# Output weights of a hybrid decoder layer: four casting loads against early memory-to-memory casts and one plain load

**Profile.** One profiled execution on the slowest core, in us unless ns is written; L12 is line 12 of the kernel. 1 busy time (PEld: TensorE's weight loads), 2 busy tenths in 40 slices (PEclk: granted clock), 3 DMA queues, 4 the chain that ended last, 5 costly groups with the idle time before them and its releaser, 6 DMA issues.

```text
span 781.6 us, 14161 instructions; the slowest of 8 cores (763.7 to 781.6 us)
## 1 busy us (share of the span) xinstructions
PE 675.1 (86%) x4464; PEld 355.2 (45%) x4464; DVE 407.9 (52%) x966; ACT 357.8 (46%) x676; POOL 175.7 (22%) x217
## 2 busy tenths in 40 slices
PE   1699799989998998878965638998999999999895
PEld 0256455545554555444433314554444444444442
DVE  3205755798589768747163205753455422332356
ACT  0233446565657565832573404454534455545400
POOL 8001322246235514543163002100210000000000
PEclk9879999999999999999997959999999999999988
DMA  9994698279928991999989999525932240011131
GB/s 105 155 184 89 82 146 128 66 109 113 197 57 130 145 181 20 162 170 145 166 128 234 179 167 147 109 90 172 144 56 84 79 162 1 30 53 28 55 135 81
DMA packets 67719, 91.48 MB, mean 117 GB/s; under 512 B 6848, under 2 KB 58176, under 8 KB 66624
## 3 DMA queue, kind: packets, MB, share of 16 engines
q0 software_dynamic: 59008, 58.46, 53.3%
q1 hardware_dynamic: 8640, 32.12, 12.1%
HBM read 133.30 MB, written 14.68 MB: 189 GB/s over the span
## 4 chain that ended last, share of the span: by engine, by line
PE 66%; DMA 13%; DVE 9%; issue 5%; ACT 3%; POOL 3%; DVEq 0%; ACTq 0%; POOLq 0%; SPq 0%
PE ps L591 17%; PE ps L801 15%; DMA arena<-w_in 10%; PE ps L585 8%; PE ps L758 5%; PE ps L602 3%; DMA arena<-pos 3%; PE ps L724 3%; PE ps L722 3%; PE ps L677 1%; POOL arena L1322 1%; DVE arena L1066 1%; DVE arena L1065 1%; PE ps L689 1%; POOL arena L1361 1%
## 5 line engine op out<-in xcount | busy, mean ns | idle before, releaser
L591 PE MATMUL ps<-arena 128*128 128x512 bf16 x896 | 256.6, 399 | 35.7 <-DMA arena<-xT 16.2
L966 ACT ACTIVATE arena<-ps 128x512 bf16<-128x512 f32 (+1 forms) x176 | 100.3, 577 | 111.2 <-PE ps L724 53.7
L801 PE MATMUL ps<-arena 128*128 128x512 bf16 x512 | 129.2, 386 | 0.8 <-ACT arena L973 0.8
L591 PEld LDWEIGHTS ps<-arena 128*128 128x128 bf16 x896 | 82.5, 102 | 92.9 <-issue 51.9
L585 PE MATMUL ps<-arena 128*128 128x512 bf16 x384 | 94.6, 391 | 18.4 <-DMA arena<-w_in 17.7
L1322 POOL DMA_DIRECT2D arena<-w_in x43 | 38.8, 903 | 181.4 <-PE ps L591 119.7
L758 PE MATMUL ps<-arena 128*128 128x129 bf16 x672 | 67.8, 223 | 7.6 <-ACT arena L966 5.5
L801 PEld LDWEIGHTS ps<-arena 128*128 128x128 bf16 x512 | 46.1, 99 | 49.1 <-issue 9.6
L1361 POOL TENSOR_TENSOR arena<-arena 128x512 bf16<-128x512 f32 x32 | 40.6, 1268 | 117.3 <-DVE arena L1066 117.3
L758 PEld LDWEIGHTS ps<-arena 128*128 128x128 bf16 x672 | 46.6, 99 | 41.7 <-issue 22.7
L862 ACT ACTIVATE arena<-ps 128x512 bf16<-128x512 f32 x64 | 37.6, 595 | 61.0 <-PE ps L585 50.1
(11 more groups left out here) (150 smaller groups left out, 923.0 us busy)
## 6 DMA issues: line engine op xcount, KB each, us to landing
arena<-w_in POOLq DMA_DIRECT2D x39, 1024.0 KB, 12.8
arena<-x SPq DMA_DIRECT2D x16, 512.0 KB, 3.6
y<-arena SPq DMA_DIRECT2D x16, 512.0 KB, 2.6
arena<-xT POOLq DMA_DIRECT2D x7, 1024.0 KB, 18.8
catm_s<-arena SPq DMA_DIRECT2D x4, 1024.0 KB, 7.1
arena<-w_out POOLq DMA_DIRECT2D x4, 1024.0 KB, 30.4
arena<-catm_s SPq DMA_DIRECT2D x4, 1024.0 KB, 6.6
trig_s<-arena SPq DMA_DIRECT2D x4, 512.0 KB, 7.0
```

What stands on the lines that cost most here:

```text
L591: mm = pe.matmul(ps[b][:], WR[sl][:, kc, cs], X[xslot(kind, j)[1]][:, kc, :], start=kc == 0, stop=kc == 7)
L801: mm = pe.matmul(ps[b][:], src, WO[:, kc, half * 512:(half + 1) * 512], start=kc == 0, stop=kc == 15)
L966: act.activation(out=E[:, idx % 4, lo:hi], in_=ps[BANK["s", idx]][:, lo:hi], func=AF.Exp, scale=SC128).then_inc(*bank.freed(("s", idx)))
```

**Timings so far.**

- profiled execution: 783.19 us, span 781.6 us on the slowest core (cores: 763.7 to 781.6)
- TensorE busy: 675.1 us (86%)
- chain that ended last: PE 66%, DMA 13%, DVE 9%, issue 5%, POOL 3%
- software queue (GpSimd's loads): 58.46 MB, 53.3% of the span
- TensorE's granted clock, 410-430, 430-450, 450-470 us: 0.74, 0.94, 0.54
- DMA share, 170-190, 190-210, 210-230 us (tile two): 0.90, 1.09, 0.51
- DMA share, 250-270, 270-290, 290-310 us (tile three): 0.87, 1.12, 0.19
- TensorE's waits for a DMA, 168-316 us: none listed

**Computes.**

```python
proj = x @ w_in                                   # (2048, 1024) @ (1024, 5120) per core
x_m, z_m, q_a, k_a, v_a, z_a, q_c, z_c = _split_cols(proj, IN_SPLITS)
x_conv = silu(causal_conv(x_m)); q_m, k_m, v_m = blockdiag(...)
out_m = (norm(mlstm_chunkwise(q_m, k_m, v_m, gates)) + skip * x_conv) * silu(z_m)   # width 1024
out_a = moba_attention(rotary(q_a), rotary(k_a), v_a) * silu(z_a)                   # width 512
out_c = memory_attention(q_c, mem, w_mem_kv) * silu(z_c)                            # width 512
mixed = concatenate([out_m, out_a, out_c], -1) @ w_out                              # (2048, 2048) @ (2048, 1024)
y = layer_norm(ALPHA * x + mixed, ln_g, ln_b)
```

**Change tried.** The float32 output weights are cast by eight DMAs from memory to a bf16 buffer in memory, four during the second tile of the first stage and four during the third, all issued by GpSimd. At the place where GpSimd issued the four casting loads, SyncE now issues one load of 4 MB without a cast, after the same waits and one for the eighth cast.

```diff
         for c in range(8):
             fill += tile("zm", c, j)
             if j < 3 and c % 2 == 1:
                 fill.append((0, ("trv", j + 1, c // 2)))
+            if j in (1, 2) and c % 2 == 0:
+                fill.append((0, ("castwo", 4 * j - 4 + c // 2)))
...
+    wob_d = nc.dram_tensor("wob_s", [P, 16, 1024], BF16, kind="Internal").ap()
...
# TensorE, output()
-                        w.wait_ge(*d_wo[3])
+                        w.wait_ge(*d_wo["w"])
...
# GpSimd
-                    elif kind == "ldwo":
-                        w.wait_ge(*d_cats[3])
-                        w.wait_ge(*hn[3, 3, 3])
-                        w.wait_ge(*bank.is_free(("tr", 3, 3)))
-                        for q4 in range(4):
-                            load(d_wo, (q4,), WO[:, 4 * q4:4 * q4 + 4, :], w_out_v[:, 4 * q4:4 * q4 + 4, :])
+                    elif kind == "castwo":
+                        load(d_wos, a, wob_d[:, 2 * a[0]:2 * a[0] + 2, :], w_out_v[:, 2 * a[0]:2 * a[0] + 2, :])
...
# SyncE
+                    if kind == "ldwo":
+                        w.wait_ge(*d_cats[3])
+                        w.wait_ge(*hn[3, 3, 3])
+                        w.wait_ge(*bank.is_free(("tr", 3, 3)))
+                        w.wait_ge(*d_wos[7])
+                        sp.dma_start(out=WO, in_=wob_d).then_inc(*d_wo.inc("w"))
```

More of the change, by code:

```diff
@@ L454, in build_nc @@
         d_mem, d_wo, d_ln = sig("d_mem", 16), sig("d_wo", 16), sig("d_ln", 16)
+        d_wos = sig("d_wos", 16)
         d_cats, d_catl = sig("d_cats", 16), [sig("d_catl%d" % k, 16) for k in range(2)]
@@ L1480, in _ @@
                     kind, a = ev[0], ev[1:]
-                    if kind == "tra":
+                    if kind == "ldwo":
[4 more added lines that the diff above has]
+                        sp.dma_start(out=WO, in_=wob_d).then_inc(*d_wo.inc("w"))
+                    elif kind == "tra":
                         spill_trig(*a)
```

**Estimate beforehand.** The prediction took TensorE to bound the kernel. It summed 7 (stall) + 15 (weight wait) + 3 (clock) - 2 (added casts) = 23 us gained, giving 760 us, range 749 to 774 us.

**Outcome.** New time over old: 1.0196, so slower.

The changed kernel takes 796.54 us (median, 794.64 to 798.42) against 779.74 to 783.39 us in three runs of the kernel before: ratio of the means 1.0196, interval 1.0148 to 1.0244. It is slower by about 15 us; the forecast was 760 us. Runs in which one die ran at a lower clock (the one of 839.26 us among them) are left out of every comparison; for one experiment, the load in sixteen pieces, this leaves two runs.

The account below looks back on a forecast made before the run.

Parts of the forecast that it names:

- The step that failed: Tiles two and three: eight added casts find idle queue time and TensorE waits for no load there; cost 2 us.
- The price of a cast: Software queue, tiles two and three: 7.1 us per MB, so 3.6 us per half-megabyte piece, 14 us per tile.
- The counter-case: Memory-to-memory casts at half rate hold up projection weights behind them, half unhidden: costs 29 us, ends near 787 us.
- The GpSimd stall: GpSimd's spill wait and four load issues stall rotary additions, VectorE and TensorE: 7.2 us removed nearly whole, counted as 7.
- The weight behind the output weights: Weight load queued behind four casting loads: of TensorE's 17.4 us wait 0 to 5 stay, 15 counted as gained.
- The plain load itself: On SyncE's hardware queue: needs about 12 us and has over 40 before the first output matmul.
- The clock: Over the two TensorE waits the clock no longer drops (0.74 and 0.54), returning about 3 us.

**Why the prediction was wrong.**

**The main cause.** The eight casts stand in GpSimd's queue ahead of projection weights that TensorE needs as soon as they land. The casts alone, with the old loading of the output weights, took the kernel from 780.8 to 810.7 us. Moving the four casts of a tile, and nothing else, behind that tile's last weight load took the changed kernel from 796.5 to 775.3 us, and the waits for weights in these tiles from 16.8 to 26.2 us on the eight cores to 2.4 to 5.0. The move also took the casts into a stretch in which the DMA engines had been idle; whether the order in the queue or the busy engines count for more, no run separates.

**The step that failed: "the queue has idle time there and TensorE waits for no load in these tiles; I count 2 us".** The idle time was in the tile, but not where the casts were put. Before the change the DMA engines were 90 to 109% busy in the first part of tile two (170 to 210 us) and 51% busy in the 20 us after it; the casts were issued in the first part. The absence of a wait meant that the weights came in time, not that they had time to spare: with the casts ahead, a weight issued at the same moment as before landed after 36.1 us in place of 19.2, and TensorE waited. The cost was 30 us, not 2.

**The price of a cast was too low.** The estimate of 3.6 us per piece came from the queue's mean over the whole kernel, which is that of casts from memory to the chip. With little else in the queue a cast from memory to memory took 4.9 us per half megabyte, so 20 us per tile in place of 14. Over the 80 us of tile two the engines had been 76% busy before the change, so idle for about 19 us: by these figures four casts at the estimated price would have fitted there, and at the measured one they do not quite. Even behind the last weight load they delayed the next tile's weights, and 2.4 to 5.0 us of waits stayed.

**The way it could fail was named, at nearly the right price.** The counter-case was casts that run at half the estimated rate and hold up the projection weights behind them, for 29 us, ending near 787 us. The casts did hold those weights up, at about three quarters of the estimated rate, and cost 30 us. That the price came so near is partly luck: the rate was better than assumed and less of the time was hidden. The time ended 9.5 us above 787 because the gains on the other side were smaller, as follows. Whether casts at the full estimated rate would have cost less, no run shows.

**The GpSimd stall: right.** TensorE's wait of 7.2 us through GpSimd and VectorE was to go nearly whole; it fell to at most 0.6 us on the eight cores once GpSimd no longer waited for the spill and issued four loads.

**The weight behind the output weights: mostly wrong.** On the core of the profile before, TensorE waited 17.4 us for it, of which 0 to 5 were expected to stay and 15 were counted as gained. The wait was 12.7 to 17.4 us on the eight cores before and 8.8 to 12.4 after: a mean of 5 us gained. For its landing the prediction allowed 15 to 25 us "against the plain load's traffic"; it took 32. The plain load itself, put at about 12 us, took 25.0 from issue to landing; no output matmul waited for it, but the weight did. In 6 us beside the plain load, 62 of its packets carried 2.00 MB and 63 of the casting load's 0.06 MB. The Trainium skill, "DMA: Bandwidth & Descriptors", in "Queues, rings and completion order", says that each engine goes round the queues it has work for, a packet at a time; the equal counts here, and 521 against 522 when the plain load was cut into 2 KB rows, agree. Holding the plain load until that weight had landed freed the weight (12.7 us) and put 12.1 us of waiting on the next one, at 799.3 us; cutting it into sixteen loads freed the weight too and made two other waits of 5.3 and 5.7 us. So the plain load in place of the four casting ones is worth 14 us (810.7 to 796.5) and not the 25 counted for it (7 for the stall, 15 for the wait, 3 for the clock); holding it together with the late casts brought no more either (773.8 against 775.3 us).

**The clock: given back at the first wait only.** About 3 us were counted for the clock that fell over the two waits. On core 3 the granted clock in 20 us around the first wait rose from 0.74 before to 1.00 after the change (414 to 434 and 420 to 440 us), on core 2 from 0.74 to 0.91. In 30 us around the wait that stayed it was 0.66 before and 0.77 after on core 3 (445 to 475 and 442 to 472 us), and 0.77 in both on core 2, a mix of the two levels (2.4 and 1.2 GHz). In tiles two and three it fell: on core 2 it was 0.94 and 0.92, where the same core had 0.98 in both before. After a wait of 5.0 us there, four matmuls took 1.86 us that take 1.03 at the full level. What this is worth in all was not measured.

**The sum as measured.** The casts cost 30 us where 2 were counted, and the plain load gave 14 where 25 were: 780.8 + 30 - 14 = 797 us. Both terms come from the same run of the casts alone, so that they add up to the measured 796.5 tests nothing; each was measured with the casts in their early place. With the casts behind the last loads the kernel took 775.3 us, 0.7% below the kernel before (780.8).

**What to carry to other kernels.**

A tile without a wait for its loads is not a tile with room: look at where in the tile the queue runs empty, put background transfers behind the last load that somebody waits for, and check that they end before the next one is issued. When one transfer is taken out of a queue's way, see what the engines do with its bytes in the other queue: here large rows there left casting loads with small ones 8% of the engines' time. A price for a transfer is read from one with the same source and destination.

**What the runs showed of the hardware that was not expected.**

- With little else in the queue, a cast from memory to memory ran at 106 GB/s written (1.06 MB in 10 us at 98.7% of 16 engines).
- While both had packets to send, two queues on the same engines advanced packet for packet, whatever the size: 62 against 63 packets with 2.00 against 0.06 MB, 76 against 76 with 2.49 against 0.08 MB, and 522 against 521 with 0.95 against 0.52 MB.
- In each pair of neighbouring cores one is slower by 8 to 19 us, before and after the change (781.6 beside 763.7 before, 796.8 beside 778.3 after, cores 3 and 2 having changed places); why was not tried.
